# Depthwise convolution of a two-block layer: ScalarE computes half of the products that GpSimd adds up

**Profile.** How to read it: one execution, slowest core, us unless ns; L and a number is a source line. 1 busy time by engine, 2 the same in 40 slices (tenths; PEclk the granted TensorE clock), 3 DMA queues, 4 the chain that set the end, 5 groups by cost and what they waited for, 6 DMA issues and landing times.

```text
span 1257.0 us, 14295 instructions
## 1 busy us (share of the span) xinstructions
PE 1107.7 (88%) x5044; PEld 745.9 (59%) x5044; DVE 971.3 (77%) x1964; ACT 564.0 (45%) x1036; POOL 574.8 (46%) x554
## 2 busy tenths in 40 slices
PE   6999999999999998999588987888878897787777
PEld 6989898888989888977344532444324442232222
DVE  5489999967799866787898678886788867787755
ACT  5476768764446434696323333233332333222311
POOL 0099999999800000000444544544544444344432
PEclk9999999999999999999899999999999999999999
DMA  6544343443455554435799999999999999999996
GB/s 249 209 156 160 132 145 135 151 150 139 163 201 188 214 172 170 170 104 223 307 425 428 427 427 427 427 426 427 427 426 427 427 427 426 426 424 427 423 427 270
DMA packets 53944, 374.28 MB, mean 298 GB/s; under 512 B 6896, under 2 KB 6896, under 8 KB 9200
## 3 DMA queue, kind: packets, MB, share of 16 engines
q0 software_dynamic: 37152, 268.45, 50.7%
q1 hardware_dynamic: 14512, 100.67, 22.0%
q10 hardware_dynamic: 2208, 4.24, 1.0%
HBM read 372.29 MB, written 1.05 MB: 297 GB/s over the span
## 4 chain that ended last, share of the span: by engine, by line
PE 28%; DMA 24%; POOL 22%; DVE 19%; issue 3%; ACT 3%; ACTq 0%; POOLq 0%; DVEq 0%; SPq 0%
DMA big<-in_experts,big 11%; POOL conv_acc L2314 11%; POOL big L2310 10%; PE unit L760 9%; PE unit L443 5%; PE unit L445 5%; PE unit L444 5%; DMA conv_in<-in_experts,big 5%; DMA work_two<-in_experts,big 4%; DMA row<-in_experts,big 4%; DVE row L1959 3%; DVE w_lo L1505 2%; DVE big L1959 2%; DVE big L1865 2%; DVE big L1862 2%
## 5 line engine op out<-in xcount | busy, mean ns | idle before, releaser
L1229 ACT ACTIVATE probs<-ident,big 128x128 f32<-128x128 f32 x255 | 102.5, 402 | 430.2 <-DVE big L1969 430.2
L443 PE MATMUL unit<-in_hi,w_hi 128*128 128x256 f32 x800 | 263.3, 329 | 4.1 <-DVE w_lo L1505 4.0
L760 PE MATMUL unit<-row,probs 128*128 128x512 f32 x448 | 213.9, 607 | 47.4 <-ACT probs L1229 47.2
L1505 DVE TENSOR_TENSOR w_lo<-w_raw,w_hi 128x2048 fp32r<-128x2048 f32 x89 | 205.5, 2316 | 56.7 <-ACT w_hi L885 56.7
L444 PE MATMUL unit<-in_lo,w_hi 128*128 128x256 f32 x800 | 227.2, 284 | 0.0
L445 PE MATMUL unit<-in_hi,w_lo 128*128 128x256 f32 x800 | 227.1, 284 | 0.0
L885 ACT CAST w_hi<-w_raw 128x2048 fp32r<-128x2048 f32 x89 | 169.1, 1905 | 106.5 <-DMA w_raw<-in_weights 60.6
L760 PE MATMUL unit<-big,probs 128*128 128x512 f32 x344 | 166.7, 613 | 40.9 <-ACT probs L1229 40.8
L2333 POOL DMA_INDIRECT row<-in_experts,big x112 | 133.9, 1196 | 132.1 <-PE unit L760 116.4
L760 PEld LDWEIGHTS unit<-row,probs 128*128 128x128 f32 x448 | 77.8, 190 | 157.7 <-ACT probs L1229 99.5
L443 PEld LDWEIGHTS unit<-in_hi,w_hi 128*128 128x128 f32 x800 | 154.4, 193 | 26.7 <-issue 20.9
(11 more groups left out here) (313 smaller groups left out, 1611.0 us busy)
## 6 DMA issues: line engine op xcount, KB each, us to landing
w_raw<-in_weights SPq DMA_DIRECT2D x90, 1024.0 KB, 4.8
w_waiting<-in_weights SPq DMA_DIRECT2D x2, 1024.0 KB, 8.3
row<-in_experts,big POOLq DMA_INDIRECT x112, 14.8
big<-in_experts,big POOLq DMA_INDIRECT x89, 12.9
big<-in_x SPq DMA_DIRECT2D x2, 512.0 KB, 5.2
big<-in_mem ACTq DMA_DIRECT2D x1, 1024.0 KB, 4.9
big<-in_x ACTq DMA_DIRECT2D x1, 1024.0 KB, 5.0
big<-in_sub_keys_t ACTq DMA_DIRECT2D x1, 1024.0 KB, 6.3
```

Of the source, the lines that this page charges most:

```text
L443: e.matmul(unit[:, to], *hi_hi, start=first, stop=False)
L760: m = e.matmul(unit[:, half * 512:(half + 1) * 512], diag_places[g % 12], UV.ap(g)[:, D + half * 512:D + (half + 1) * 512], start=first, s ...
L1229: e.activation(diag_places[g % 12], ident[:, :], ACT.Copy, scale=here).then_inc(*mark("diag", g))
L1505: e.tensor_tensor(lo_part[:, :, :], raw.ap(p)[:, :, :], hi_part[:, :, :].bitcast(F32), ALU.subtract).then_inc(*mark("lo", p))
```

**Timings so far.**

| what | value |
| --- | --- |
| time, median of 3 runs (lowest to highest) | 1261.03 us (1259.3 to 1262.95) |
| the profiled execution: its time, its span | 1259.03 us, 1257.0 us |
| busy: TensorE / VectorE / ScalarE / GpSimd | 1107.7 / 971.3 / 564.0 / 574.8 us |
| TensorE busy in 0:60, 60:120, 120:180 | 49.66, 58.76, 57.84 us |
| TensorE busy in 180:240, 240:300, 300:340, 340:380 | 59.69, 60.00, 40.00, 36.99 us |
| granted clock from 0 to 460 us, share of full | 1.00 |
| GpSimd adds of the convolution, L2314 | 135, mean 1001 ns |
| GpSimd products, L2310 | 135, mean 963 ns |
| VectorE taps, L1528 | 105, median 697 ns |
| end of GpSimd's last add (341.35 + 0.74) | 342.1 us |
| start of the channel sum on VectorE, L1733 | 358.56 us |

**Computes.**

```python
a, b = jnp.split(a_glu, 2, axis=-1)
u = a * jax.nn.sigmoid(b)
u = lax.conv_general_dilated(
    u, dw[:, None, :], window_strides=(1,), padding=[(CONV_K - 1, 0)],
    dimension_numbers=("NWC", "WIO", "NWC"), feature_group_count=CONV_CH) + dw_b
u = layer_norm(u, ln_g, ln_b)
u = jax.nn.silu(u) * jax.nn.silu(gate)
return u @ w_proj
...
mem_h = rms_norm(mem, mem_norm_g[l])
```

**Patch.** The convolution's tiles are dealt out anew. VectorE has tiles 0 and 1 and nothing else; GpSimd has 2 to 7 in three pairs. Of each pair, ScalarE computes the products of the first tile for taps 1 to 30 into seven buffers (90 products), GpSimd those of the second into one, and GpSimd adds both. ScalarE's products stand behind its casts: two behind each piece in the attention slots, three in dg0, dg1 and xg0. VectorE's taps become two behind each piece. The root mean square and the scaling of the memory tokens move from the first attention slot to behind the slot ub0.

```diff
-POOL_TILES = (3, 4, 5, 6, 7)
-SHARED_TILE, POOL_TAPS = 7, 16
+POOL_TILES = (2, 3, 4, 5, 6, 7)
...
-        conv_places = [big[3][:, i * T:(i + 1) * T] for i in range(2)]
+        conv_places = [big[3][:, i * T:(i + 1) * T] for i in range(KT)]
+        act_products = [(t, k) for t in POOL_TILES[::2] for k in range(1, CONV_K)]
+        act_place = {use: 1 + i % (KT - 1) for i, use in enumerate(act_products)}
...
-            def ahead(s, between=()):
+            products_left = list(act_products)
+
+            def conv_products(n):
+                for _ in range(min(n, len(products_left))):
+                    t, k = products_left.pop(0)
+                    i = act_products.index((t, k))
+                    before_it = act_products[i - (KT - 1)] if i >= KT - 1 else None
+                    for wait in W(("u", t // 4), ("gains", None), ("in_lo", "x", KT - 1),
+                                  ("tap", *before_it) if before_it else None):
+                        e.wait_ge(*wait)
+                    e.activation(conv_places[act_place[t, k]], conv_in[:, t, k:k + T], ACT.Copy,
+                                 scale=v("conv_dw", t * CONV_K + k)).then_inc(
+                        *mark("act product", (t, k)))
+
+            def ahead(s, between=(), products=0):
                 hi(s.pieces[0] + 2)
+                conv_products(products)
                 for f in between:
                     f()
                 hi(s.pieces[1] + 2)
+                conv_products(products)
...
+                    if i == 0:
+                        inverse_rms("mem", mem_tm, lambda half: ("loaded", "mem"))
+                        scale_tokens("mem", mem_tm, mem_tm)
...
-                ahead(s, between=exps)
-                if n == 0:
-                    inverse_rms("mem", mem_tm, lambda half: ("loaded", "mem"))
-                    scale_tokens("mem", mem_tm, mem_tm)
+                ahead(s, between=exps, products=2)
...
             for name in ("dg0", "dg1"):
-                ahead(slot[name])
+                ahead(slot[name], products=3)
                 half_tanh(name)
-            ahead(slot["xg0"])
+            ahead(slot["xg0"], products=3)
...
-                ahead(s, between=norms, convolve=3 if n < 4 else 2 if n < 16 else 4)
+                ahead(s, between=norms, convolve=2)
...
-            ahead(slot["dg1"], convolve=4, taps=shared_taps)
+            ahead(slot["dg1"])
             gate_slot("dg1", half_of(q_cm, 1), ("normed", "dn1"))
-            ahead(slot["xg0"], convolve=4, taps=shared_taps)
+            ahead(slot["xg0"])
             conv_sum()
...
-            def convolve(tiles):
...
+            def convolve(by_act, own):
+                for k in range(CONV_K):
...
+                    for wait in W(("tap", own, k - 1)):
+                        e.wait_ge(*wait)
+                    e.tensor_scalar(conv_places[0], conv_in[:, own, k:k + T],
+                                    v("conv_dw", own * CONV_K + k), 1.0, ALU.mult,
+                                    ALU.mult).then_inc(*mark("pool_product", (own, k)))
+                    for t, place, product in (
+                            (by_act, act_place.get((by_act, k)), ("act product", (by_act, k))),
+                            (own, 0, ("pool_product", (own, k)))):
+                        dst = conv_acc[:, t, :]
+                        for wait in W(("tap", t, k - 1), product):
+                            e.wait_ge(*wait)
+                        e.tensor_tensor(dst, dst, conv_places[place], ALU.add).then_inc(
+                            *mark("pool_tap", None, ("tap", t, k),
+                                  *([("conv", t)] if k == CONV_K - 1 else [])))
...
-            convolve(POOL_TILES[0:2])
-            convolve(POOL_TILES[2:4])
-            convolve(POOL_TILES[4:])
+            for i in range(0, len(POOL_TILES), 2):
+                convolve(*POOL_TILES[i:i + 2])
```

More of the change, by code:

```diff
@@ L1497, in dve @@
             taps = [(k, t) for k in range(CONV_K) for t in range(KT) if t not in POOL_TILES]
-            shared_taps = [(k, SHARED_TILE) for k in range(POOL_TAPS, CONV_K)]
             def lo(p):
@@ L1515, in first_lo, with convolve_some @@
                                 ALU.subtract).then_inc(*mark("lo", 0 if half else "first half"))
-            def convolve_some(n, taps=taps):
+            def convolve_some(n):
                 for _ in range(min(n, len(taps))):
@@ L1530, in convolve_some, with ahead @@
                     i.then_inc(*mark("conv_tap", None, *done))
-            def ahead(s, between=(), convolve=3, taps=taps):
+            def ahead(s, between=(), convolve=0):
                 for part in range(PIECES):
                     lo(s.pieces[part] + 2)
-                    convolve_some(convolve, taps)
+                    convolve_some(convolve)
                     if part == 0:
@@ L2026, in dve @@
             for s in slots[:4]:
-                ahead(s, convolve=0)
+                ahead(s)
                 if s.name[:2] == "ub":
@@ L2294, in pool @@
             W = Reached(at)
-            def convolve(tiles):
[L2297 to L2302, removed]
+            def convolve(by_act, own):
+                for k in range(CONV_K):
+                    if k == 0:
+                        for t in (by_act, own):
@@ L2303, in convolve @@
                             for wait in W(("u", t // 4), ("gains", None), ("in_lo", "x", KT - 1)):
                                 e.wait_ge(*wait)
[L2305 to L2315, removed]
+                            e.tensor_scalar(conv_acc[:, t, :], conv_in[:, t, 0:T],
+                                            v("conv_dw", t * CONV_K), v("conv_dw_b", t), ALU.mult,
+                                            ALU.add).then_inc(
+                                *mark("pool_tap", None, ("tap", t, 0)))
@@ new lines, in convolve @@
+                        continue
+                    for wait in W(("tap", own, k - 1)):
[12 more added lines that the diff above has]
+                                  *([("conv", t)] if k == CONV_K - 1 else [])))
```

**Estimate beforehand.** TensorE was taken to bound 60 to 380 us, the gathers the time behind 620 us. Minus 2.8 (stall), plus 1 (products), plus 1 (sum), minus about 0.7 (freer VectorE) made minus 1.5: 1259.5 us, range 1254 to 1266.

**Effect.** Slower: a run takes 0.98% more time than it did.

The kernel after took 1271.41 us (median of 4 runs, 1270.6 to 1272.96), the kernel before beside it 1260.16 us; the ratio is 1.0098, 95% interval 1.0084 to 1.0111. The change costs 11.3 us, where 1.5 us of gain were forecast, and the time lies above the range.

The account below looks back on a forecast made before the run.

Parts of the forecast that it names:

- What bounds the stretch: From 60 to 380 us TensorE sets the pace, busy 313.28 of 320 us; gains made before 620 us pass to the end.
- GpSimd's total hardly moves: GpSimd's products and adds: 265 us before (135 and 135), 267 us now (90 products, 180 adds).
- VectorE's wait for GpSimd goes, and 2.8 us of TensorE with it: Near the end, between the gates: VectorE's 5.4 us wait for GpSimd disappears, giving TensorE back 2.8 us.
- GpSimd ends near 355 to 359 us: After ScalarE's last three products, GpSimd needs 2 to 3 us per group, ending later than its 342 us before.
- It waits at the sum 2 to 5 us, with 1 us of that felt: VectorE reaches the channel sum near 353 us and waits 2 to 5 us; TensorE feels 1 us.
- The products cost TensorE 0 to 2 us: ScalarE's 90 added products, 32 to 45 us mostly in idle time, cost TensorE 0 to 2 us; 1 us summed.
- Minus 0.7 us for the freer VectorE: VectorE drops 46 taps, some 32 us of work; this was to save about 0.7 us.
- The memory norm moved forward: Moved three slots earlier, it takes ScalarE some 5 us, covered by TensorE's buffers: nothing won or lost within 1 us.
- The way to slower that was named: ScalarE holds casts back awaiting free product buffers; TensorE starves 0.4 us in 20 slots, 8 us, giving 1268; slower: 0.20.

**Why the prediction was wrong.**

Forecast were 1259.5 us, 1.5 us less than before. The main cause of the 1271.41 us: ScalarE hands its products over at four to an attention slot, one in 3.6 us (68 in the 245 us from 64.2 to 309.1 us), while GpSimd needs 3.2 us for the group that goes with each, one product of its own and two adds (245 us less 24.6 us of waits, for 68 groups). GpSimd, one engine with one order of work, therefore idles 24.6 us between 95 and 310 us, after its first wait, and at 310 us has 22 of 90 groups left, 60 us of work. It ends at 369.8 us instead of 342.1; VectorE waits 17.5 us ahead of the channel sum, in which it adds up all tiles; TensorE, the engine that sets the pace, stands idle 8.7 and 5.8 us behind it. With one product more in each attention slot, and so none left for the slots behind, the kernel took 1256.37 us where the change took 1271.41.

The two rates could be compared ahead of time. In the trace of the kernel before, the first casts of the first and of the eighteenth attention slot are these:

```profile
62.69 1.89 ACT L885 CAST w_hi<-w_raw 128x2048 fp32r<-128x2048 f32 x1
...
308.29 1.91 ACT L885 CAST w_hi<-w_raw 128x2048 fp32r<-128x2048 f32 x1
```

Seventeen slots in 245.6 us are 14.4 us for each: four products in a slot are one in 3.6 us, against three GpSimd operations of about 1 us. That says that GpSimd idles for about a sixth of the time. Measured was a tenth of 245 us, as a group took 3.2 us.

Point by point:

- **What bounds the stretch: held.** TensorE's busy time paces 60 to 380 us, and the loss passed to the end. Compared matmul by matmul with before, it was 1.0 us ahead at 363 us and 12.7 us behind at 404 us. By 380 us it had lost 9.75 us of busy time against before (353.19 and 362.94 us), and its busy time over the whole span, for the same 5044 matmuls, grew by 2.6 us (1107.7 to 1110.3). Together 12.4 us, which is the difference of the two spans; its idle time behind 380 us is the same (132.2 and 132.3 us). GpSimd's first gather starts 12.8 us later (622.05 and 609.28 us) and nothing is made good after it.
- **"GpSimd's total hardly moves": held, but it was the wrong number.** Forecast 267 us for adds and products; measured 173.1 for the adds and 96.6 for the products in 60 to 420 us, 269.7 us. The sum of an engine's work says when it ends only if it is never kept waiting.
- **"VectorE's wait for GpSimd goes, and 2.8 us of TensorE with it": held, once GpSimd is fed.** With five products a slot TensorE is busy 40.00 of 40 us from 340 to 380 us, where it was 36.99 before, and the kernel is 2.7 us faster than before (1256.37 and 1259.04 us). This gain was there to be had; in the change it lies under the new wait.
- **"GpSimd ends near 355 to 359 us": the step that failed.** The argument looked at when the last three products come (forecast 347 to 352 us; they came at 349.8 to 355.4) and let three groups follow them. That takes it for granted that GpSimd is level with ScalarE at that point. It was level at 310 us, for the last time. Then 22 products came in 46 us, one in 2.1 us, and GpSimd takes 2.7 us a group there; by 355 us the seven buffers were full and seven groups were still open: at 1.97 us each they are the 13.9 us from 355.9 to 369.8. What the step left out is the 24.6 us of idle time before 310 us: idle time of an engine whose work fills the whole stretch moves its end.
- **"It waits at the sum 2 to 5 us, with 1 us of that felt": the term of the sum that this step mis-sized.** The 1 us was 14.5 us of idle TensorE, behind 17.5 us of wait. Before, VectorE's wait of 5.4 us for GpSimd cost TensorE 2.8 us; this one is felt nearly whole, and in two parts, since VectorE's order puts the next low parts behind the sum.
- **"The products cost TensorE 0 to 2 us": held.** 0.45 to 0.5 us each. TensorE was 1.3 us ahead of before at 28 us, ahead of the first product, and still 1.0 us ahead at 363 us. ScalarE's wait ahead of the exponentials shrank from 17.3 to 6.3 us, so part of the products went into it. With all 90 products made at their places, but GpSimd waiting for none of them and ScalarE for no freed buffer, the kernel took 1254.67 us, faster than before.
- **"Minus 0.7 us for the freer VectorE": not measured by itself.** VectorE's work fell by 25 us, where 32 us were forecast.
- **The memory norm moved forward: held.** Put back, the kernel took 1271.62 us.
- **The way to slower that was named was another one.** ScalarE held back by full buffers does occur, 7.9 us in the change, but where it occurs most, 35.6 us with five products a slot, it costs TensorE some 2.5 us of waits for probabilities, and the kernel is still faster than before. That its 1268 us lie near the measured time is chance.

**What to carry to other kernels.**

When one engine is to make what another consumes, compare the rates in the stretch where they run side by side, not only the totals and the time of the last item: if the supplier is slower per item than the consumer, each early gap moves the consumer's end, and a burst at the end fills the buffers and repairs nothing. Set the supply a little above the consumer's rate and let the ring of buffers do the pacing; here a supplier that waited 35.6 us for buffers went with a kernel 0.2% faster than before, and a consumer that waited 24.6 us for items cost 1%. An engine without spare time, as GpSimd was from 64 to 342 us, must not be made to wait, even if it is busy for less than half of the whole span.

**What the runs showed of the hardware.**

A gap of TensorE cost more than its length. In the kernel after, it began its last matmul before the gap at 363.4 us and stood until 372.4 us; the granted clock was 0.52 in 366 to 372 us, 0.50 in 372 to 378 us and 0.56 in 378 to 384 us, that is the lower level of 1.2 GHz for most of it, and 1.00 again from 384 us. The chain of waits of the kernel after shows matmuls of 128x512 that follow each other in 0.43 us and, from 383.5 us, in 0.23 us:

```profile
382.32 0.43 PE unit L444
382.74 0.43 PE unit L445
383.17 0.33 PE unit L446
383.50 0.24 PE unit L444
383.74 0.23 PE unit L445
```

The 2.6 us by which TensorE's busy time grew should come from this and from a shorter dip at 144 to 150 us (granted clock 0.72), where matmuls of 128x256 followed each other in 0.21 us instead of 0.12 us; how the two share it was not measured.

Taking 46 taps from VectorE did not make GpSimd's operations shorter: adds 1001 and 981 ns, products 963 and 1085 ns, before and after. They are stretched by VectorE's long operations instead. In the kernel after, an add took 0.73 us with VectorE idle (41 adds), 0.91 us where VectorE ran only taps beside it (27 adds), and up to 2.9 us where it ran the low part of a piece. A product took 0.48 us at 358.17 us, with VectorE idle, and 3.45 us at 343.39 us, where VectorE ran an operation of 1.36 us (343.02) and the low part of a piece of 2.28 us (344.30) back to back. The low parts are in the change as before it, one for each piece. The Trainium skill (SBUF — State Buffer, "Who interferes with whom") states that VectorE and GpSimd share one pair of ports as an exclusive lock, not as a split of bandwidth; this trace agrees, with those 3.45 us.
